# Norms between the layers taken by half rows, casts of the transposed rows on ScalarE, an earlier first unit of the second mixer, output by tiles

### What does this kernel compute?

```python
def rmsnorm(x, gain):
    y = x * lax.rsqrt(jnp.mean(x * x, axis=-1, keepdims=True) + 1e-6)
    return y * gain

# layers one and two
for layer in range(2):
    h = rmsnorm(x, pre_norm[layer])
    y = (even_mixer, odd_mixer)[layer](h, ...)
    x = x + rmsnorm(y, post_norm[layer])
# layers three and four
h = x
for layer in range(2):
    h = h + hybrid_mixer(rms_norm(h, norm1_g[layer]), w_in[layer], ..., w_out[layer], lb)
    h = h + expert_choice_ffn(rms_norm(h, norm2_g[layer]), w_router[layer],
                              w_gate[layer], w_up[layer], w_down[layer])
return rms_norm(h, final_norm_g)
```

### What does the change do?

The norms between the layers go by half rows of 512 columns: squares, scaling, sums, and the last scaling, each half with its own semaphore. The first half's sum of squares is turned into the bias of the square root by one small ScalarE instruction, and the second half's sum is its input. TensorE counts `half_ps` when the first 512 columns of a tile of the mixer's output are complete. A transpose of four blocks waits for its own half of a row. The high part of the transposed rows is made by ScalarE (`gain_high`) where VectorE made it; VectorE makes the gained rows of both halves, then the low parts. After the first expert stage, VectorE takes tile 0 from the scaling to the gained rows before it turns to tile 1, and makes all parts of both tiles behind that; the first unit of the second hybrid mixer waits for gained rows alone (`full_ready`), and for the parts ahead of its second unit. The output is sent in two transfers, one for each tile.

```diff
--- before.py
+++ after.py
@@ -431,7 +431,12 @@
         x_ready = sem("x_ready")
         std_ready = sem("std_ready")
         tile0_ps = sem("tile0_ps")
+        half_ps = sem("half_ps")
         xs_ready = sem("xs_ready")
+        sum_half = sem("sum_half")
+        gain_hi = sem("gain_hi")
+        gained = sem("gained")
+        full_ready = sem("full_ready")
         xt_ps = sem("xt_ps")
         xT_ready = sem("xT_ready")
         dense_out = sem("dense_out")
@@ -580,9 +585,10 @@
                         load_moe(turn * TURN_E + j // 6, j, turn)
                 for j in range(6 * TURN_E * (NE // TURN_E), 6 * NE):
                     load_moe(j // 6, j)
-            sp.wait_ge(final_done, NT)
-            sp.dma_start(out.rearrange("(i p) n -> p i n", p=P), xs[:]).then_inc(out_sent, 16)
-            sp.wait_ge(out_sent, 16)
+            for i in range(NT):
+                sp.wait_ge(final_done, i + 1)
+                sp.dma_start(out[i * P:(i + 1) * P, :], xs[:, i, :]).then_inc(out_sent, 16)
+            sp.wait_ge(out_sent, 16 * NT)
 
 
         @block.gpsimd
@@ -678,14 +684,33 @@
             def norm_between(last, k):
 
                 load_sqrt()
-                for i in range(NT):
-                    if i == 0:
-                        act.wait_ge(tile0_ps, k)
-                    else:
-                        act.wait_ge(unit_done, last + 1)
-                    rms(i, DP[i][:].rearrange("p a b -> p (a b)"))
-                    act.wait_ge(x_ready, 2 * (k - 1) + i + 1)
-                    rms(i, x[:, i, :])
+                at = 2 * (k - 1)
+                dense_rms = lambda i: rms_halves(i, DP[i], (half_ps, at + i + 1), (tile0_ps, k) if i == 0 else (unit_done, last + 1))
+                sum_rms = lambda i: rms_halves(i, x[:, i, :].rearrange("p (b n) -> p b n", b=2), (sum_half, at + i + 1),
+                                               (x_ready, at + i + 1))
+                dense_rms(0)
+                sum_rms(0)
+                dense_rms(1)
+                gain_high(0, at)
+                sum_rms(1)
+                gain_high(1, at)
+
+            def rms_halves(i, of, first, second):
+
+                act.wait_ge(*first)
+                own.link(s.activation(xs[:, i, 0:512], of[:, 0, :], ACT.Square, accum_out=stat[:, 7, 0:1]))
+                own.go(s.activation(stat[:, 7, 1:2], stat[:, 7, 0:1], ACT.Identity, scale=1.0 / D, bias=eps[:]))
+                act.wait_ge(*second)
+                own.link(s.activation(xs[:, i, 512:1024], of[:, 1, :], ACT.Square, accum_out=ssq[:, i:i + 1]))
+                s.activation(std[:, i:i + 1], ssq[:, i:i + 1], ACT.Sqrt, scale=1.0 / D, bias=stat[:, 7, 1:2]).then_inc(std_ready, 1)
+
+            def gain_high(i, at):
+
+                for half in range(2):
+                    c = slice(4 * half, 4 * half + 4)
+                    act.wait_ge(gained, 2 * (at + i) + half + 1)
+                    s.activation(xT_r[:, c, i * P:(i + 1) * P], xs[:].rearrange("p i (c s) -> p c i s", c=DC)[:, c, i, :],
+                                 ACT.Copy).then_inc(gain_hi, 1)
 
             def tok_out(u, dst, lo, scale=1.0, d=None):
 
@@ -942,7 +967,7 @@
             tt, ts, stt = v.tensor_tensor, v.tensor_scalar, v.scalar_tensor_tensor
             v.memset(eps[:], EPS).then_inc(eps_set, 1)
 
-            count = {"std": 0, "xt": 0}
+            count = {"std": 0, "xt": 0, "hi": 0}
 
             def inverse(i):
 
@@ -953,7 +978,9 @@
             def normalise(i):
 
                 inverse(i)
-                ts(xs[:, i, :], x[:, i, :], rstd[:, i:i + 1], None, ALU.mult).then_inc(xs_ready, 1)
+                for b in range(2):
+                    half = slice(512 * b, 512 * b + 512)
+                    ts(xs[:, i, half], x[:, i, half], rstd[:, i:i + 1], None, ALU.mult).then_inc(xs_ready, 1)
 
             def gain_out(i, name, low=None):
 
@@ -963,25 +990,34 @@
                     g = vc(name)[:, 4 * half:4 * half + 4].unsqueeze(2).to_broadcast([P, 4, P])
                     if low is not None:
                         c = slice(4 * half, 4 * half + 4)
-                        full = xs[:].rearrange("p i (c s) -> p c i s", c=DC)[:, c, i, :]
-                        hi = xT_r[:, c, i * P:(i + 1) * P]
-                        own.link(tt(full, WB[2 * i + half][:].rearrange("p (c s) -> p c s", c=4), g, ALU.mult))
-                        own.link(v.tensor_copy(hi, full))
-                        tt(low[:, c, i, :], full, hi.bitcast(F32), ALU.subtract).then_inc(xT_ready, 1)
+                        tt(xs[:].rearrange("p i (c s) -> p c i s", c=DC)[:, c, i, :],
+                           WB[2 * i + half][:].rearrange("p (c s) -> p c s", c=4), g, ALU.mult).then_inc(gained, 1)
                         continue
                     tt(xT[:, 4 * half:4 * half + 4, i * P:(i + 1) * P],
                        WB[2 * i + half][:].rearrange("p (c s) -> p c s", c=4), g, ALU.mult).then_inc(xT_ready, 1)
+                for half in range(2 if low is not None else 0):
+                    count["hi"] += 1
+                    dve.wait_ge(gain_hi, count["hi"])
+                    c = slice(4 * half, 4 * half + 4)
+                    tt(low[:, c, i, :], xs[:].rearrange("p i (c s) -> p c i s", c=DC)[:, c, i, :],
+                       xT_r[:, c, i * P:(i + 1) * P].bitcast(F32), ALU.subtract).then_inc(xT_ready, 1)
 
             def norm_between(k, name):
 
                 dve.wait_ge(row_in, 16 * k)
                 for i in range(NT):
                     inverse(i)
-                    stt(xs[:, i, :], DP[i][:].rearrange("p b n -> p (b n)"), rstd[:, i:i + 1], row[:], ALU.mult,
-                        ALU.mult).then_inc(dense_out, 1)
-                    dve.wait_ge(dense_out, {1: 14, 2: 24}[k] + i + 1)
-                    tt(x[:, i, :], x[:, i, :], xs[:, i, :], ALU.add).then_inc(x_ready, 1)
+                    for b in range(2):
+                        half = slice(512 * b, 512 * b + 512)
+                        ins = stt(xs[:, i, half], DP[i][:, b, :], rstd[:, i:i + 1], row[:, half], ALU.mult, ALU.mult)
+                        if b:
+                            ins.then_inc(dense_out, 1)
+                            dve.wait_ge(dense_out, {1: 14, 2: 24}[k] + i + 1)
+                        else:
+                            own.link(ins)
+                        tt(x[:, i, half], x[:, i, half], xs[:, i, half], ALU.add).then_inc((sum_half, x_ready)[b], 1)
                     dve.wait_ge(x_ready, 2 * (k - 1) + i + 1)
+                    dve.wait_ge(sum_half, 2 * (k - 1) + i + 1)
                     normalise(i)
                     gain_out(i, name, x_lo if k == 1 else x_lo2)
 
@@ -1423,12 +1459,26 @@
                         tt(x[:, i, 512 * b:512 * b + 512].rearrange("p (r n) -> p r n", r=2),
                            x[:, i, 512 * b:512 * b + 512].rearrange("p (r n) -> p r n", r=2),
                            DP[b][:, :, 256 * i:256 * i + 256], ALU.add).then_inc(x_ready, 1)
-                dve.wait_ge(x_ready, 10 + 6 * l)
                 if l == 0:
+                    rows_of = lambda c, i: xs[:].rearrange("p i (c s) -> p c i s", c=DC)[:, c, i, :]
                     for i in range(NT):
+                        dve.wait_ge(x_ready, 8 + 2 * i)
                         normalise(i)
+                        for half in range(2):
+                            count["xt"] += 1
+                            dve.wait_ge(xt_ps, count["xt"])
+                            c = slice(4 * half, 4 * half + 4)
+                            tt(rows_of(c, i), WB[2 * i + half][:].rearrange("p (c s) -> p c s", c=4),
+                               vc("n1_1")[:, c].unsqueeze(2).to_broadcast([P, 4, P]), ALU.mult).then_inc(full_ready, 1)
+                    dve.wait_ge(full_ready, 4)
                     for i in range(NT):
-                        gain_out(i, "n1_1", x_lo2)
+                        for half in range(2):
+                            c = slice(4 * half, 4 * half + 4)
+                            hi = xT_r[:, c, i * P:(i + 1) * P]
+                            own.link(v.tensor_copy(hi, rows_of(c, i)))
+                            tt(x_lo2[:, c, i, :], rows_of(c, i), hi.bitcast(F32), ALU.subtract).then_inc(xT_ready, 1)
+                else:
+                    dve.wait_ge(x_ready, 16)
             dve.wait_ge(row_in, 48)
             for i in range(NT):
                 inverse(i)
@@ -1507,21 +1557,24 @@
                                 continue
                             last = mm(DP[i][:, n, :], act_T[k][:, i * P:(i + 1) * P], w[:, k, 512 * n:512 * n + 512],
                                       start=first and k == 0, stop=last_unit and k == 3)
+                        if last_unit and n == 0:
+                            last.then_inc(half_ps, 1)
                     if i == 0 and last_unit:
                         last.then_inc(tile0_ps, 1)
                 last.then_inc(unit_done, 1)
 
-            count = {"xs": 0, "xT": 0}
```

(22 more changed lines are left out.)

### What does the profiler show before the change?

How to read it: one execution, slowest core, us unless ns; L and a number is a source line. 1 busy time by engine, 2 the same in 40 slices (tenths; PEclk the granted TensorE clock), 3 DMA queues, 4 the chain that set the end, 5 groups by cost and what they waited for, 6 DMA issues and landing times.

```text
span 1718.8 us, 28202 instructions
## 1 busy us (share of the span) xinstructions
PE 1333.8 (78%) x12496; PEld 927.3 (54%) x12496; DVE 576.7 (34%) x806; ACT 413.3 (24%) x506; POOL 134.7 (8%) x155
## 2 busy tenths in 40 slices
PE   7999889999899987566666665989986656656665
PEld 5688768997788853232332332778853223322232
DVE  7855775355578430000000001496430000000001
ACT  5236234443353321010101011443311000101011
POOL 0220300000024000000000000034000000000000
PEclk9999999999899989898898888999989897889887
DMA  9134243554343599999999999333699999999996
GB/s 324 50 123 147 111 166 120 176 207 156 138 147 123 207 406 426 426 428 425 428 426 426 427 425 411 135 136 123 254 398 425 424 428 424 428 425 427 426 425 290
DMA packets 86148, 516.38 MB, mean 300 GB/s; under 512 B 6336, under 2 KB 6464, under 8 KB 53056
## 3 DMA queue, kind: packets, MB, share of 16 engines
q1 hardware_dynamic: 82576, 509.20, 73.0%
q0 software_dynamic: 992, 3.42, 0.6%
q10 hardware_dynamic: 2512, 2.75, 0.5%
HBM read 514.30 MB, written 1.05 MB: 300 GB/s over the span
## 4 chain that ended last, share of the span: by engine, by line
DMA 47%; PE 38%; DVE 7%; ACT 3%; issue 3%; POOL 1%; SPq 1%; DVEq 0%; ACTq 0%; POOLq 0%
DMA ring<-in_w_down 24%; DMA ring<-in_w_gate 19%; PE dense L1457 8%; PE dense L1458 8%; PE dense L1459 8%; DMA ring<-in_w_up 2%; PE dense L1474 2%; PE bank L1935 2%; PE bank L1960 2%; ACT ring_parts L773 1%; DVE work L1292 1%; DMA ring<-in_w_in 1%; PE dense L1491 1%; DVE ring_parts L1122 1%; DVE work L1283 1%
## 5 line engine op out<-in xcount | busy, mean ns | idle before, releaser
L1935 PE MATMUL bank<-ring,work 128*32 128x256 f32 x2688 | 203.0, 456 | 146.9 <-DMA ring<-in_w_up 90.1
L1935 PEld LDWEIGHTS bank<-ring,work 128*32 128x32 f32 x2688 | 92.8, 127 | 252.5 <-DMA ring<-in_w_up 110.7
L1122 DVE TENSOR_TENSOR ring_parts<-ring,ring_parts 128x4096 fp32r<-128x4096 f32 (+1 forms) x44 | 184.7, 4207 | 109.3 <-ACT ring_parts L773 109.2
L1389 DVE TENSOR_TENSOR work<-work,bank 128x256 f32<-128x256 f32 x32 | 13.5, 422 | 569.7 <-ACT work L926 569.7
L926 ACT ACTIVATE work<-bank 128x256 f32<-128x256 f32 x32 | 12.3, 384 | 752.3 <-PE bank L1935 752.3
L773 ACT ACTIVATE ring_parts<-ring 128x4096 fp32r<-128x4096 f32 (+1 forms) x45 | 154.1, 3431 | 109.5 <-DMA ring<-in_w_in 50.7
L1935 PE MATMUL bank<-work 128*32 128x256 f32 x1408 | 108.0, 461 | 74.5 <-DMA work<-in_w_up 42.0
L1457 PE MATMUL dense<-xT_parts,ring_parts 128*128 128x256 f32 x448 | 130.4, 291 | 2.7 <-DVE ring_parts L1122 2.7
L1960 PE MATMUL bank<-ring,work 128*32 128x256 f32 x1344 | 86.7, 402 | 56.8 <-DMA ring<-in_w_down 49.7
L1459 PE MATMUL dense<-xT_parts,ring_parts 128*128 128x256 f32 x448 | 127.8, 285 | 0.0
L1935 PEld LDWEIGHTS bank<-work 128*32 128x32 f32 x1408 | 50.8, 127 | 128.2 <-DMA work<-in_w_up 53.1
(11 more groups left out here) (325 smaller groups left out, 2210.9 us busy)
## 6 DMA issues: line engine op xcount, KB each, us to landing
ring<-in_w_gate SPq DMA_DIRECT2D x42, 2048.0 KB, 40.9
ring<-in_w_up SPq DMA_DIRECT2D x42, 2048.0 KB, 40.9
ring<-in_w_down SPq DMA_DIRECT2D x42, 2048.0 KB, 40.9
work<-in_w_gate SPq DMA_DIRECT2D x22, 2048.0 KB, 40.6
work<-in_w_up SPq DMA_DIRECT2D x22, 2048.0 KB, 40.8
work<-in_w_down SPq DMA_DIRECT2D x22, 2048.0 KB, 40.7
ring<-in_w_in SPq DMA_DIRECT2D x18, 2048.0 KB, 8.4
ring<-in_even_w_in SPq DMA_DIRECT2D x10, 2048.0 KB, 9.9
```

What stands on the lines that cost most here:

```text
L1122: tt(lo, slot_of(u), hi.bitcast(F32), ALU.subtract).then_inc(lo_done, 1)
L1935: last = mm(WB[0][32 * q:32 * q + 32, 256 * (j % 2):256 * (j % 2) + 256], xeT[:, 4 * (j // 2) + k, :], w[:, k * D + 256 * q:k * D + 256 * ...
```

### What were the times without the change?

| | before |
|---|---|
| median of three runs | 1723.46 us |
| the profiled execution, its own time | 1720.64 us |
| its span in the trace | 1718.8 us |
| TensorE (PE) busy | 1333.8 us, 78% |
| VectorE (DVE) busy | 576.7 us, 34% |
| ScalarE (ACT) busy | 413.3 us, 24% |
| chain that ended last | DMA 47%, PE 38%, DVE 7%, ACT 3%, issue 3% |
| mean granted TensorE clock | 0.922 |

### Faster or slower?

Change in run time: -0.27%.

Over 20 runs each, the changed kernel takes 1718.42 us median (1715.89 to 1723.48), the kernel before 1723.61 us (1719.82 to 1727.95). The ratio is 0.9973, 95% interval 0.9966 to 0.9981, so 4.7 us (3.3 to 5.9) less by the ratio; the two medians themselves lie 5.2 us apart. The direction is the one forecast; the size is well under half of it, and the time lies outside the range.

The account below looks back on a forecast made before the run. It took chained short waits from ScalarE to VectorE and TensorE to bound the four places, with DMA-bound expert streams shifting whole. 3.7 + 3.9 + 3.6 + 1.1 = 12.3 us less gave 1711.3 us, between 1707.5 and 1716.

Parts of the forecast that it names:

- the weights are in place: At the four changed places, the claim that weights are ready and only the chain of short waits counts; no size of its own.
- TensorE works without a gap behind it, so it carries: Third crossing: the float32 unit's earlier start was to pass on whole, 3.6 us.
- First crossing: From the squares at 244.37 to the first product at 255.69, and tile 1 after it: 3.7 us saved in all.
- The 1 us forecast for tile 1: First crossing: tile 1 waits for the same steps again and gains about 1 us more.
- the 2.7 forecast for tile 0: First crossing: halves and casts on ScalarE make tile 0 ready 2.7 us sooner.
- the work by half rows: First crossing: squares by halves save 1.0 us; scaling and transposing by halves start the gain about 0.6 us sooner.
- until TensorE's own products bind: First crossing: tile 1's further gain of about 1 us lasts up to this limit, 3.7 us in all.
- Second crossing: Same steps as the first; the chain leaves through VectorE into the weight cast at 442.84, some 3.9 us sooner.
- The casts on ScalarE: First crossing, tile 0: VectorE's 3.7 us on gains and both parts become 2.6 us, saving 1.1.
- Third crossing: Float32 unit no longer waits for the other tile's scaling (1.3 us) or tile 0's casts and lows (2.3): 3.6 us.
- End: After the last scaling the output takes 4.4 us; sending half of it sooner saves 1.1 us.
- The fear on the other side: ScalarE table changes or queueing behind tile 1's squares, over 3 us per early crossing: 1729 us; chance of slower 0.03.

### Why was the prediction wrong?

The prediction was 1711.3 us, 12.3 us less than before; measured are 4.7 us less. It followed one chain, the rows of x, through the four places that the change touches (three crossings, where the rows of x pass from one layer to the next, and the end), and took everything beside that chain as ready. At a crossing, times are counted from ScalarE's first square behind the last products of tile 0 (the first 128 tokens; tile 1 is the other 128), at the third from the first square of x.

The main cause at the first two crossings, forecast with 7.6 us together and found with 1.2 and 2.0, is that the step "the weights are in place" was wrong. TensorE's last wait there is for a weight in two parts, whose high part ScalarE makes and whose low part VectorE makes from it, and the change puts the casts of tile 1's rows ahead of that weight in ScalarE's order. With the weight's cast moved ahead of tile 1's work, and nothing else, the two crossings took 26.89 and 24.34 us, against 28.05 and 27.48 in the changed kernel and 29.25 and 29.43 in the kernel before: 4.3 us come back, the waits of 1.5 and 3.1 us for the weight disappear, and the ratio goes from 0.9973 to 0.9952. Of the 3.1 us, though, the kernel before had 2.7 already, which the forecast overlooked as well. The rest of what is missing there is a sum that was too large for the rows themselves. At the third crossing, 3.6 us forecast and none found in the pair of traces, the step that failed is "TensorE works without a gap behind it, so it carries".

- **First crossing, between layers one and two: 3.7 us forecast, 1.2 found.** On the rows of x, the time from the first square to tile 1's first product fell from 20.95 us (265.32 - 244.37) to 18.13 (266.29 - 248.16), 2.8 us less. The 1 us forecast for tile 1 came; the 2.7 forecast for tile 0 were 1.8. The mis-sized term is the work by half rows, 1.6 us forecast and 0.8 found: the two squares became 0.4 us shorter each (1.12 to 0.70 us, 1.16 to 0.73) and the scaling ahead of the transposes 0.3 (0.77 to 0.50), but VectorE's scaling and sum by halves took 0.3 longer (2.56 to 2.87). The forecast then let the gain stand "until TensorE's own products bind". They bind at tile 1, and 5.6 us later the weight binds instead. TensorE was through with tile 1's products 23.7 us after the first square, where it had been 26.5 before, but the weight's low part was complete after 25.1 us, hardly sooner than the 25.3 of before (265.19 and 4.43 for one low part). ScalarE, which cast the next weights from 259.71 on in the kernel before, with VectorE still on tile 1, starts on them at 265.16 in the changed kernel, and TensorE waits 1.5 us.
- **Second crossing, between layers two and three: 3.9 forecast, 2.0 found.** The forecast said itself that the chain leaves through the weight cast on ScalarE, and took it to move as much as the rows. That cast came 1.95 us sooner. Most of the difference is in the rows again: VectorE finished with tile 1 2.4 us sooner, 18.5 us after the first square and not 20.9. It waits 1.0 us for tile 1's transposes (0.75 before), since TensorE first runs products of tile 0 at a granted clock of 0.50 (0.43 us each). The other 0.45 us are lost in ScalarE's order: it casts tile 1's rows (1.23 us), loads its table for the sigmoid, and only then comes to the weight. That load took 1.28 us in both kernels, but before it lay in idle time at 436.98, while the new cast pushes it to 441.83, onto the chain. The Trainium skill, "ScalarE: Activation LUTs", section "What ACT_TABLE_LOAD costs", gives about 1283 ns for the load, and the trace agrees; it adds about 1380 ns for a drain, and here the trace differs, as ScalarE's next instruction starts at 443.12 us, 1.29 us after the load's start.
- **The casts on ScalarE, counted with 1.1 us on tile 0**, which would be 4.4 for both tiles of both crossings. They do make tile 0 ready 1.0 us sooner (9.57 us after the first square, 10.56 with the casts on VectorE). Yet with them back on VectorE and all else as changed, the first crossing was only 0.1 us longer (28.15 us) and the second 0.9 (28.38 us): they shorten VectorE's work on a tile, and most of that is lost again in ScalarE's queue. The rest of the gain at these crossings, some 2 us, is that of the work by half rows.
- **Third crossing, behind the first expert stage: 3.6 forecast, none found in the pair of traces, 0.9 us between the means of a few, 0.7 by the times.** The mixer's first unit, multiplied in float32, starts 5.08 us after the first square and not 7.46, 2.4 us sooner. The forecast had 3.6, since it counted 1.3 us for the other tile's scaling and left out that the gains then wait for tile 0's transposes, which take 1.99 us at the low clock. Of the 2.4 us, 0.87 go to tile 1's transposes, which had been done ahead of the unit and now stand in it, and 1.8 to the clock: the unit's first eight records took 5.33 us, where 14.00 us for 32 make 3.5. The granted clock was 0.50, 1.2 GHz, from 1060 to 1076 us, and 0.54 over 1076 to 1078. The changed crossing took 21.58, 21.55, 22.61 and 22.93 us in four traces, the clock low at the unit's start each time; the old order took 21.46, 23.01 and 24.62 us in three, with the clock full at the start in the first alone. The means are 22.2 and 23.0 us. The changed crossing alone, put into the kernel before, measured 0.9996 of its time (0.9983 to 1.0010), and the old one, put back into the changed kernel, 0.9977 where that has 0.9973; neither is clear of the noise. The trace of before, from which the forecast was read, was the luckiest of the three: a second execution of the same instructions took 23.01 us. What sets the clock there stays open: with four products put into the gap ahead of the transposes, it was low at the unit's start all the same. The Trainium skill, "TensorE: Matmul & The Clock Gate", section "Part 1: The HAM clock gate", says that the number of slow products at a kernel's start varies from run to run of one kernel; this unit, in the midst of a kernel, varied too, with 14.00 and 15.55 us in the two executions of the same instructions.
- **End, 1.1 forecast, 1.4 found.** The tail from the last VectorE instruction to the end fell from 4.43 to 3.07 us; with the output by tiles put alone into the kernel before it was 3.17 us.
- **The fear on the other side** was a slowdown by table changes and queueing behind tile 1's squares. ScalarE loads a table 65 times in both kernels. The queue is real, but it takes gains back and doesn't turn them into a loss.

The range failed because its terms added up the shortenings of one chain at four places and allowed 1 or 2 us for everything that ran beside it.

### What carries over to other kernels?

Before work is moved to an engine that looks idle, look at what that engine does next and who waits for that. A wait placed in its instruction stream holds back everything behind it, here a 3.6 us weight cast that used to fill the idle time. The remedy that brought back 4.3 us was to put the long, ready work first. When a chain is shortened by several microseconds, price the second chain beside it, since that one sets the end as soon as it is overtaken. Where TensorE comes out of idle time, one trace is one draw of the clock: the same unit of 32 records took 14.00 to 17.03 us in three traces.

### What was not expected of the hardware?

- TensorE's pace after the first expert stage differs from one trace to the next by up to 3 us, for one float32 unit in the same order (14.00, 15.55 and 17.03 us; the first two with all instructions up to there the same); the granted clock rose before the unit, 3 us into it, or 6 us into it.
- Four products in the gap, 1.99 us of work at the full clock with 1.83 us of idle time behind them, did not keep it up: the clock fell between 1069.5 and 1070.0 us, the unit after them started at 1070.34 with a granted clock of 0.50, and its first eight records took 6.76 us.
- The first crossing is reached at 244.3 to 248.2 us over eight traces, with almost the same instructions ahead of it. This scatter of 4 us is as large as the effect of the whole change, and only stretches within one trace could tell the parts apart.
